# Expert weight loads at the seam between output projection and experts: two buffers swapped, the first loads issued later

## What was changed

The first two pairs of slots are swapped: experts 0, 4, 8, 12 use the two parts of `oT`, and experts 1, 5, 9, 13 use `wide` and `ring`. The order of SyncE's waits and loads follows: expert 0's loads come after product 6 of the last pair and behind block 0's rows; expert 1's come after the last product and after the scatters of the last two tiles have landed, where they came before these two waits. In the kernel before, expert 0's up weights were issued after product 2 of the last pair and its down weights after product 5. Blocks, products and all else stay.

```diff
-        up_slot = [wide[:, :], oT_flat[:, 0:UW], reg_b[:, 0:UW], ring[:, 1, :]]
-        down_slot = [ring[:, 0, 0:2 * D], oT_flat[:, UW:EW], reg_b[:, UW:EW], reg_a[:, 4608 - 2 * D:4608]]
+        up_slot = [oT_flat[:, 0:UW], wide[:, :], reg_b[:, 0:UW], ring[:, 1, :]]
+        down_slot = [oT_flat[:, UW:EW], ring[:, 0, 0:2 * D], reg_b[:, UW:EW], reg_a[:, 4608 - 2 * D:4608]]
...
-                last_pair = PRODUCTS * (T // 2 - 1)
-                sp.wait_ge(out_mm, last_pair + 2)
-                load_up(sp, 0, 0)
-                sp.wait_ge(out_mm, last_pair + 5)
-                load_down(sp, 0, 0)
-                sp.wait_ge(out_mm, last_pair + 6)
+                sp.wait_ge(out_mm, PRODUCTS * T // 2 - 1)
                 sp.wait_ge(scattered_first, 16 * TOP * FROM_BLOCKS * (layer + 1))
                 sp.dma_start(x_in[0], block_rows[0]).then_inc(block_in[0], 16)
+                load_up(sp, 0, 0)
+                load_down(sp, 0, 0)
+                sp.wait_ge(out_mm, PRODUCTS * T // 2)
+                sp.wait_ge(scattered, 16 * TOP * (T - FROM_BLOCKS) * (layer + 1))
                 load_up(sp, 1, 1)
                 load_down(sp, 1, 1)
-                sp.wait_ge(out_mm, last_pair + 7)
-                sp.wait_ge(scattered, 16 * TOP * (T - FROM_BLOCKS) * (layer + 1))
                 sp.wait_ge(block_in[1], 16)
                 for b in range(2, SLOTS):
```

## The program it belongs to

```python
def hierarchical_moe(h, w_group, b_group, w_expert, b_expert, w1, w3, w2):
...
    combine = jnp.sum(jax.nn.one_hot(expert_id, MOE_N_EXPERTS, dtype=F32) * top_w[..., None], axis=-2)
    a = jnp.einsum('bsd,edf->bsef', h, w1)
    b = jnp.einsum('bsd,edf->bsef', h, w3)
    hid = jax.nn.silu(a) * b * combine[..., None].astype(h.dtype)
    return jnp.einsum('bsef,efd->bsd', hid, w2)

def encoder_trunk(...):
    for l in range(DEPTH):
        h = rms_norm(x, norm_mix_g[l])
        x = x + hybrid_mixer(...)
        h = rms_norm(x, norm_ffn_g[l])
        x = x + hierarchical_moe(...)
    return rms_norm(x, final_norm_g)
```

## Where the time went without the edit

| | |
|---|---|
| median of three | 2102.63 us (2101.31 to 2105.18) |
| the profiled execution's own time | 2105.18 us |
| its span in the trace | 2103.3 us |
| TensorE matmul busy | 1996.2 us (95%) |
| VectorE busy | 1037.7 us (49%) |
| ScalarE busy | 527.4 us (25%) |
| HBM read / written | 250.24 MB / 112.20 MB |
| mean granted TensorE clock | 0.981 of full |

### One profiled run, no edit

How to read it: one execution, slowest core, us unless ns; L and a number is a source line. 1 busy time by engine, 2 the same in 40 slices (tenths; PEclk the granted TensorE clock), 3 DMA queues, 4 the chain that set the end, 5 groups by cost and what they waited for, 6 DMA issues and landing times. The chain is left out here.

```text
span 2103.3 us, 24261 instructions
## 1 busy us (share of the span) xinstructions
PE 1996.2 (95%) x8820; PEld 1257.0 (60%) x8820; DVE 1037.7 (49%) x1898; ACT 527.4 (25%) x1126; POOL 351.5 (17%) x278
## 2 busy tenths in 40 slices
PE   7999999999998999999599999999999999999991
PEld 4555656555555556888455556645555655578871
DVE  3588516353544876111275883344534469641114
ACT  2233312445330001111123332134454200111111
POOL 2322220111120012000233222102112100210003
PEclk9999999999999999999899999999999999999996
DMA  5555648111217406998641211211221273279965
GB/s 217 187 202 222 248 191 320 55 71 70 81 61 296 161 21 230 392 399 310 225 187 40 86 71 56 81 50 66 105 81 45 83 280 124 91 290 418 373 229 190
DMA packets 67398, 362.97 MB, mean 173 GB/s; under 512 B 5809, under 2 KB 6193, under 8 KB 54065
## 3 DMA queue, kind: packets, MB, share of 16 engines
q1 hardware_dynamic: 42656, 278.57, 34.5%
q10 hardware_dynamic: 17712, 57.68, 6.9%
q0 software_dynamic: 6912, 25.17, 3.2%
HBM read 250.24 MB, written 112.20 MB: 172 GB/s over the span
## 5 line engine op out<-in xcount | busy, mean ns | idle before, releaser
L736 PE MATMUL bank<-hT,ring 128*128 128x384 f32 x1056 | 359.7, 490 | 2.9 <-ACT gbuf L927 2.9
L736 PE MATMUL bank<-x,ring 128*128 128x384 f32 x1056 | 359.7, 490 | 1.2 <-POOL ring L1244 1.2
L736 PEld LDWEIGHTS bank<-hT,ring 128*128 128x128 f32 x1056 | 195.6, 190 | 152.3 <-issue 29.9
L736 PEld LDWEIGHTS bank<-x,ring 128*128 128x128 f32 x1056 | 195.0, 190 | 143.0 <-issue 21.7
L1058 DVE SCALAR_TENSOR_TENSOR reg_a<-cvx,pp,reg_a 128x783 f32<-128x783 f32 x120 | 142.8, 1190 | 4.3
L900 ACT ACTIVATE sums<-bank 128x384 f32<-128x384 f32 x132 | 64.9, 491 | 289.0 <-PE bank L736 287.9
L714 PE MATMUL bank<-ring,hT 128*128 128x272 f32 (+1 forms) x384 | 127.9, 493 | 0.0
L1036 DVE SCALAR_TENSOR_TENSOR gbuf<-bank,sums 128x384 f32<-128x384 f32 x96 | 53.5, 558 | 136.0 <-PE bank L736 105.9
L1856 DVE SCALAR_TENSOR_TENSOR prob<-prob,bank 128x256 f32<-128x256 f32 x30 | 12.6, 421 | 202.0 <-ACT prob L1630 202.0
L714 PEld LDWEIGHTS bank<-ring,hT 128*128 128x128 f32 x384 | 72.5, 190 | 51.6 <-issue 43.7
L1602 ACT ACTIVATE prob<-x 128x1024 f32<-128x1024 f32 x12 | 12.7, 1059 | 335.2 <-DVE x L1733 335.2
(11 more groups left out here) (282 smaller groups left out, 3116.2 us busy)
## 6 DMA issues: line engine op xcount, KB each, us to landing
ring<-in_wd SPq DMA_DIRECT2D x26, 2048.0 KB, 8.4
blocks<-hT SPq DMA_DIRECT2D x16, 3072.0 KB, 21.1
gate_dram<-gbuf ACTq DMA_DIRECT2D x64, 384.0 KB, 2.3
ring<-gate_dram SPq DMA_DIRECT2D x16, 1536.0 KB, 6.9
wide<-in_we SPq DMA_DIRECT2D x8, 2048.0 KB, 12.9
oT<-in_we SPq DMA_DIRECT2D x8, 2048.0 KB, 12.7
reg_b<-in_we SPq DMA_DIRECT2D x8, 2048.0 KB, 12.1
ring<-in_we SPq DMA_DIRECT2D x8, 2048.0 KB, 14.0
```

The costliest lines, as they stand in the source:

```text
L736: mm = nc.tensor.matmul(bank[i % 2][:, 0:HALF], w[:, k, :], a[:, k, :], start=(k == 0 and r in (0, 1, 3)), stop=(k == 3), skip_group_check ...
```

## Measured

Run time went up by 0.65%.

| | before | after |
|---|---|---|
| median | 2102.93 us | 2115.86 us |
| lowest to highest | 2101.31 to 2105.18 | 2113.86 to 2119.64 |
| span of the profiled execution | 2103.3 us | 2115.4 us |

The medians are of four executions each; the before median had been 2102.63 us over the first three. All 25 executions of the changed kernel have a median of 2116.6 us. The ratio is 1.0065 (95% interval 1.0053 to 1.0078): the kernel became slower by about 13 us.

What follows compares the result with a forecast made beforehand. TensorE was taken to bound the kernel from the last output products into the experts. Expert 1's late weights would add 3.5 + 1.6 = 5.1 us to 2102.6, giving 2107.8 us, with a range of 2104.6 to 2113.0.

Steps and rivals of the forecast that it cites:

- the place: At expert 1's first product in each layer: its loads wait for the scatters, losing 3.5 us first, 1.6 us second.
- expert 0's later loads: Start of the experts, first layer: up weights issued behind block 0's load land by about 833.3, ahead of 840.45; costs nothing.
- its direction, slower: Whole kernel: slower by over 0.2% given chance 0.62, within 0.2% 0.35, faster by over 0.2% 0.03.
- experts 2 and later: First layer: expert 2's up load lands at 862.4, its product due at 864.0, in time; later experts have more room.
- the weights' own landing: Expert 1's up weights, sharing DMA with 1024 KB of rows, take 9.9 us: 852.5 against 848.97, second layer 1883.9 against 1882.29.
- the term for block 1's rows: Rows of blocks 1 and 2 share the DMA engines with expert 1's up weights; no separate loss given for block 1's.
- a later turn of block 1: First layer: part of expert 1's 3.5 us loss may show as this; no size of its own.

## Looking back

### Why the prediction was wrong

**The main cause.** The change moves expert 1's weight loads behind the scatters of the last two tiles, so that 3 MB of weights compete with block 1's rows for the DMA engines in a gap of about 8 us in which before only rows were loaded at first. TensorE then waited 4.92 and 3.58 us for block 1's rows, and ran slower behind the waits. With the buffers swapped as in the change and expert 1's two loads alone put back early, the kernel took 2101.7 us (ratio 0.9995 to the kernel before, 0.9985 to 1.0005). Their time of issue is thus the whole of the 13 us, as far as that interval tells.

**Right: the place.** The prediction said that expert 0's later loads cost nothing and that expert 1's, issued when the scatters have landed, would stop TensorE once in each layer. Both held, though TensorE stopped for block 1's rows and not for expert 1's weights. So did its direction, slower, and its claim that experts 2 and later are not waited for.

**Right in size, but not what bound: the weights' own landing.** The prediction put the up weights at 9.9 us behind their issue; they took 10.0 and 9.2 us. At the first seam they landed at 849.2, where expert 1's products, 8.5 us after expert 0's start at 838.87, would have come at 847.4. At the second they landed at 1888.6 against 1887.3. Had they alone been late by this, 1.8 + 1.2 = 3.0 us would have been lost, by my estimate, where the prediction had 3.5 + 1.6 = 5.1. It took the times of issue from one trace of before, where the first seam's row loads came 2.2 us after expert 0's first product; in the trace after it was 0.3 us.

**Wrong: the term for block 1's rows.** These rows have to be turned (transposed) before the last group of expert 0's columns. The prediction let them share the engines with the weights and named "a later turn of block 1" only as a part of the weights' 3.5 us, with no time of its own. It was the wait that bound, 4.92 and 3.58 us in front of the turn. Block 1's rows landed 10.3 and 9.1 us after their issue, where in the kernel before, with only block 2's rows beside them, they took 3.6 and 3.7 us. In 2.4 us with both queues at work they moved 48 packets of weights and 50 of rows, of 16 and 4 KB, so the rows got a fifth of the bytes. With the same bytes of weights in 4 KB rows, block 1's rows landed after 5.2 and 5.1 us: the delay follows the size of the other queue's packets. With only the 1 MB of down weights beside them, in 8 KB rows, it was 6.4 and 6.7 us, which fits, though there the bytes were fewer too. The turn cannot overlap with waiting for weights, since expert 0's last column group and expert 1's products stand behind it in TensorE's order. So the rows' lateness, 6.6 and 5.4 us beyond their time in the kernel before, came first and the weights' was hidden in it.

**Left out: the clock.** The prediction had no term for it. Behind the idle time of the second seam TensorE worked at 0.50 of its clock (1.2 GHz) for 5.2 us; behind the first the mean was 0.63 over 4.6 us. With 30 idle-filling products in front of the turn the work behind it ran at full clock and took 2.66 us up to expert 1 instead of 4.36 and 5.17 us: 4.2 us of the loss. With 14 such products 1.06 us of idle time were left at the second seam, and the same work took 2.71 us instead of 5.17.

**The sum as measured.** 8.5 us of waits, less 0.2 before, and 4.2 us of slow clock make 12.5 us of the 12.6 us that the two seams grew by from expert 0 to expert 1, against 5.1 us in the prediction, all of it put down to weights that came too late; the medians differ by 12.9 us. The range, up to 2113.0, missed 2115.86.

**Not the order of the two.** With block 1's rows issued first and the weights only once they had landed, the kernel took 2116.11 us, 14.3 us over before: the rows were back in 3.4 and 3.7 us, but TensorE then waited 3.52 and 5.60 us for the weights, with the slow clock behind it. Rows and weights both have to fit into the gap, and with 2 MB of weights they did not.

**Open.** Ahead of the first seam the trace after is 3.1 us earlier (block 0's rows are issued at 820.90 instead of 823.96), and 1.6 us of this are left at expert 0's first product. In the first layer of before, one group of 96 products ahead of the output products waited 3.58 us for VectorE, with a granted clock of 0.69 over the 5.5 us behind it, and took 32.89 us; in after it waited 0.89 us and took 31.20. That is 1.7 us of the 3.1. No edit touches that stretch in the first layer, and in the traces of the experiments the same wait was 0.87 to 2.80 us with 31.20 us behind it each time, so I take it for scatter between executions; no run was made on it. Which of the two waits ahead of expert 1's loads has to go, the one for the last product or the one for the scatters, no run shows either; in the trace after the first had been over for some 18 us when the second ended.

### What to carry to other kernels

When a load is moved, look first at which small transfer will then share the DMA engines with it and who waits for that one: a 512 KB load of 4 KB rows took 3.6 us beside one other of its kind and 9.1 to 10.3 us beside a load with 16 KB rows. Put the latest moment of a prefetch against the whole backlog of that gap, small rows included. Letting the small load go first did not help here, as the large one was then waited for; issuing the large one early did. Add to a wait in a stretch bounded by TensorE what the clock can take behind it: here 4.2 us behind waits of 8.5 us, and nothing behind waits of 1.8 and 2.9 us in another run.

### What the runs showed of the hardware

- Two hardware queues at work together shared by packets, not bytes (48 packets of 16 KB against 50 of 4 KB). Block 1's rows (4 KB packets) took 3.6 to 3.7 us with only block 2's beside them, 5.1 to 5.2 us beside 4 KB packets, 6.4 to 6.7 us beside 8 KB (1 MB instead of 3), 9.1 to 10.3 us beside 16 KB.
- Smaller pieces were no gift: with rows of 4 KB the up weights landed after 12.6 and 10.3 us instead of 10.0 and 9.2 us.
- Idle times of TensorE of 3.5 to 5.6 us, and one of 2.6 us, were followed by work at 1.2 GHz; two of 2.8 and 2.9 us and shorter ones, of 1.1 and 1.8 us, were not. The length alone did not decide it in these traces.
- A float32 product of 128 x 128 ran as two passes of 0.114 us: 30 of them took 6.86 us.
